# Products of the identity ahead of foreseen TensorE waits, and later steps in the RWKV stream

## The diff under test

A new step `keep_warm(n)` takes a spare bank, and TensorE multiplies the fp32 identity by itself n times into it; nothing reads the result. It is put in eleven places: before the transposes that open the FFN (44) and the MLP (24); before those of the second and third quarter of the first activation (52 each); at the start of the opened RWKV products (18), behind them (16) and behind the third RWKV product (20); at the first and the last group of the opened output projection (33, 24) and before its fourth product (13); and behind the six q, k, v products of the second block (20).

In RWKV's stream `rw_up` comes four yields behind `rw_shift` for the first token tile and two for the second, where it was one, and `rw_turn` one yield later than before.

```diff
+    def keep_warm(n):
+        bank, free, turn = spare.take()
+        step("keep_warm", n=n, bank=bank, free=free, base_in=base_in)
+        spare.release(turn, tick(s.kept_warm))
...
+    warm_for = {"ffn": 44, "mlp": 24}
     def normed_steps(src, which, key, act, scratch, ready):
...
             turned = tick(s.norm_tr)
+            if pair == 0 and key in warm_for:
+                keep_warm(warm_for[key])
             step("norm_turn", rows=rows, src=in_rows[pair], bank=bank, free=free, base_in=base_in)
...
             if i % (2 * quarter) == (5 if qd == 0 else 0):
                 turns = []
+                if qd in (1, 2):
+                    keep_warm(52)
...
                 step("rw_shift", q=q, u=u, loaded=loaded, v=v)
-                yield
+                for _ in range(4 if t == 0 else 2):
+                    yield
                 (bank,), free, (turn,) = take(1)
...
                 step("rw_mix", q=q, u=u, v=v, ex=ex)
+                yield
                 yield
                 yield
                 yield
...
         for g, parts in enumerate(groups):
             before_group(g)
+            if g in warm:
+                keep_warm(warm[g])
...
     opened(act_a, [RW_CODES, NW, NW], [never], [(0, 1), (2, 3), (4, 5), (6, 7)],
-           lambda quarter: need(f"quarter{quarter}"), park_first)
+           lambda quarter: need(f"quarter{quarter}"), park_first, {0: 18})
+    keep_warm(16)
     step("rw_tables", free=rw_start, loads=[(m.masks[name], ins[f"const_{name}"]) for name in mask_names]
          + [(m.sum_chunk, ins["const_rw_sum_chunk"])])
     rw_parked.append(park.product(act_a, rw_rows, 2 * QC))
+    keep_warm(20)
...
         opened(act_a, [NW, NW, NW], spare.remove(2), [(4, 5), (6, 7), (2, 3), (0, 1)], mixers_done,
-               lambda n, banks, done, turn: residual_epilogue(n, 2, held, last)(banks, done, turn))
+               lambda n, banks, done, turn: residual_epilogue(n, 2, held, last)(banks, done, turn), {0: 33, 3: 24})
+        keep_warm(13)
         product(act_a, KT, NW, residual_epilogue(3, 2, held, last), [4, 5, 6, 7, 2, 3, 0, 1])
...
     qkv_parked = [park.product(act_b, [proj2], j * NW) for j in range(6)]
+    keep_warm(20)
     mods[1] = 5
...
+    def keep_warm(n, bank, free, base_in, **_):
+        w.wait_ge(*base_in)
+        w.wait_ge(*free)
+        for _ in range(n):
+            done = e.matmul(bank[:, 0:P], m.ident[:, :], m.ident[:, :], start=True, stop=True)
+        done.then_inc(s.kept_warm, 1)
```

More of the change, by code:

```diff
@@ L132, in __init__ @@
         self.part_used = sem("part_used")
+        self.kept_warm = sem("kept_warm")
         self.pair_free = [sem(f"pair_free{n}") for n in range(3)]
@@ L1142, in plan_block, with opened @@
     rw_parked = []
-    def opened(act, widths, third_free, groups, before_group, finish):
+    def opened(act, widths, third_free, groups, before_group, finish, warm):
         held = [pairs.take(), pairs.take(), (psum[:, 4:6, :], None, 2)]
@@ L2208, in tensor_program @@
     work = {"products": products, "gate_out": gate_out, "norm_turn": norm_turn,
-            "codes_turn": codes_turn, "rw_up": rw_up, "rw_decay": rw_decay, "rw_turn": rw_turn, "rw_gate": rw_gate,
+            "keep_warm": keep_warm, "codes_turn": codes_turn, "rw_up": rw_up, "rw_decay": rw_decay, "rw_turn": rw_turn, "rw_gate": rw_gate,
             "rw_masked": rw_masked, "rw_level_y": rw_level_y, "rw_level_x": rw_level_x, "rw_rhs": rw_rhs,
```

## The computation

```python
# first block
mod = silu(c) @ w_ada + b_ada                       # sh1, sc1, g1, sh2, sc2, g2
h = rms_norm(x, norm_mix) * (1 + sc1) + sh1
proj = h @ w_in                                     # retention | RWKV | MoBA columns
x = x + g1 * (concat(ret_out, rwkv_out, moba_out) @ w_out)
h = rms_norm(x, norm_ffn) * (1 + sc2) + sh2
x = x + g2 * ((silu(gate) * val) @ w_down)          # val, gate from conv(h @ w_up)
x = rms_norm(x, norm_final)
# second block
h = modulate(x, norm_attn_w, sa, ca)
p = h @ w_in_2                                      # q, k, v | pool input | two gates
mix = (g_a * (heads @ w_a_up) + g_b * (pooled @ w_b_up)) @ w_o
x = x + ga * mix
x = x + gm * square(relu(modulate(x, norm_mlp_w, sm, cm) @ w_ff1)) @ w_ff2
```

## Where the time went without the edit

| | before |
|---|---|
| median of 3 runs | 3146.07 us (3142.31 to 3147.82) |
| profiled execution, its own time | 3149.18 us |
| profiled execution, its span | 3147.3 us |
| mean granted TensorE clock | 0.960 |
| PE (TensorE matmul) busy | 2845.3 us, 90% |
| DVE (VectorE) busy | 2225.7 us, 71% |
| ACT (ScalarE) busy | 1344.4 us, 43% |
| PE waits for rows_in of VectorE, before transposes | 71.1 us, 3 times, longest 44.1 |
| PE waits for w_lo of VectorE, before products | 66.7 us, 26 times, longest 6.5 |
| granted clock and PE busy, 50 to 800 us | clock 0.77 to 1.00; 29.78 to 50.00 us of each 50 |
| granted clock and PE busy, 2450 to 3100 us | clock 1.00; 50.00 us of each 50 |

### One profiled run, no edit

The page is one execution under the profiler, slowest core; times in us unless marked ns, Lnnn a source line. Parts: engine busy times, 40 slices in busy tenths (PEclk is TensorE's granted clock), DMA queues, the critical chain, the costliest instruction groups (busy, mean ns, idle before and its releaser), DMA issues. The chain is left out here.

```text
span 3147.3 us, 32819 instructions
## 1 busy us (share of the span) xinstructions
PE 2845.3 (90%) x12732; PEld 2285.8 (73%) x12732; DVE 2225.7 (71%) x2950; ACT 1344.4 (43%) x1674; POOL 132.8 (4%) x196
## 2 busy tenths in 40 slices
PE   2679989886999998999889998989998999999999
PEld 2568768765787777777667876767876888888887
DVE  6868587666777987888677667776766765555656
ACT  2333243233544444444555445554445444444443
POOL 0020111010000000000000001110000000000000
PEclk9889989888999999999999999999999999999999
DMA  8886476576666765766657985556875765555554
GB/s 346 334 309 228 153 250 210 174 285 242 231 248 236 256 245 217 252 245 235 228 184 263 319 297 195 200 191 241 297 260 199 255 226 187 181 182 186 187 187 147
DMA packets 140251, 732.21 MB, mean 233 GB/s; under 512 B 17408, under 2 KB 19264, under 8 KB 78784
## 3 DMA queue, kind: packets, MB, share of 16 engines
q1 hardware_dynamic: 72384, 504.92, 44.1%
q10 hardware_dynamic: 57280, 189.36, 17.5%
q0 software_dynamic: 10432, 35.83, 3.4%
HBM read 708.57 MB, written 21.47 MB: 232 GB/s over the span
## 5 line engine op out<-in xcount | busy, mean ns | idle before, releaser
L2501 DVE TENSOR_TENSOR w_lo<-raw,w_hi 128x1024 fp32r<-128x1024 f32 (+1 forms) x880 | 1067.6, 1222 | 570.3 <-ACT w_hi L2237 566.5
L2237 ACT ACTIVATE w_hi<-raw 128x1024 fp32r<-128x1024 f32 (+1 forms) x880 | 921.4, 1056 | 908.8 <-PE psum L1913 872.7
L1911 PE MATMUL psum<-w_hi,act_a_hi 128*128 128x512 f32 (+1 forms) x2016 | 834.3, 414 | 87.0 <-DVE w_lo L2501 55.3
L1912 PE MATMUL psum<-w_lo,act_a_hi 128*128 128x512 f32 (+1 forms) x2016 | 812.0, 403 | 0.0
L1913 PE MATMUL psum<-w_hi,act_a_lo 128*128 128x512 f32 (+1 forms) x2016 | 811.8, 403 | 0.0
L1911 PEld LDWEIGHTS psum<-w_hi,act_a_hi 128*128 128x128 f32 x2016 | 391.2, 194 | 192.7 <-DVE w_lo L2501 67.8
L1913 PEld LDWEIGHTS psum<-w_hi,act_a_lo 128*128 128x128 f32 x2016 | 390.3, 194 | 92.0
L1912 PEld LDWEIGHTS psum<-w_lo,act_a_hi 128*128 128x128 f32 x2016 | 391.5, 194 | 83.5
L1911 PE MATMUL psum<-w_hi,act_b_hi 128*128 128x512 f32 x640 | 264.3, 413 | 5.5 <-DVE w_lo L2501 5.5
L1912 PE MATMUL psum<-w_lo,act_b_hi 128*128 128x512 f32 x640 | 257.4, 402 | 0.0
L1913 PE MATMUL psum<-w_hi,act_b_lo 128*128 128x512 f32 x640 | 256.6, 401 | 0.0
(11 more groups left out here) (443 smaller groups left out, 2729.8 us busy)
## 6 DMA issues: line engine op xcount, KB each, us to landing
raw<-w_ff SPq DMA_DIRECT2D x128, 1024.0 KB, 4.8
mod_raw<-w_mod ACTq DMA_DIRECT2D x192, 512.0 KB, 5.4
raw<-w_ffn_up SPq DMA_DIRECT2D x88, 1024.0 KB, 6.3
raw<-w_in SPq DMA_DIRECT2D x80, 1024.0 KB, 6.7
mod_raw<-w_ada ACTq DMA_DIRECT2D x128, 512.0 KB, 4.8
raw<-w_ffn_down SPq DMA_DIRECT2D x44, 1024.0 KB, 5.7
raw<-w_in_moba SPq DMA_DIRECT2D x24, 1024.0 KB, 5.9
x_res<-w_ada SPq DMA_DIRECT2D x16, 1024.0 KB, 7.4
```

The costliest lines, as they stand in the source:

```text
L1911: e.matmul(out, act.hi[:, k0 + k, rows], hi[:, k, :], start=first and k == 0, stop=False)
L1912: e.matmul(out, act.hi[:, k0 + k, rows], lo[:, k, :], start=False, stop=False)
L2237: e.activation(hi, src, ACT.Copy).then_inc(s.w_hi, 1)
L2501: return e.tensor_tensor(out, a, b, op)
```

## A guess before measuring

Where the change acts, TensorE was taken to set the time twice, by waiting and then by running cold products. Terms of 12 + 1 + 6 made about 19 us less: 3127 us, range 3109 to 3144 us.

## On the chip

The kernel now needs 0.84% more time.

The changed kernel takes 3174.09 us (median; 3169.51 to 3185.67) against 3146.95 us for the kernel before, measured beside it: a ratio of 1.0084, interval 1.0063 to 1.0105. It is 27 us slower. The profiled execution spans 3167.6 us, 20.3 us more than before's.

A forecast was written before the change was run, and what follows sets the result against it.

The forecast's parts named there:

- the bursts in the opening: Two bursts of 52 (11.1 us) where TensorE waits for VectorE's modulation rows, which set that stage's end: 0 to 2 us gained.
- Eight places: From the third RWKV product to the MLP's opening, bursts fill waits and the restart behind stays at 2.4 GHz: about 12 us.
- The length of a burst: Fp32 identity products take 0.21 us each: 44 fill 9.4 of 10.84 us, 24 fill 5.1 of 6.48, ending before the data.
- The later steps: Moving rw_up puts 8.4 us of products into the 9.98 us wait for the unit's load; DMA is full, so 6 us.
- their end mostly absorbed: RWKV's and retention's later start is mostly absorbed, since the output projection begins with MoBA's columns; no size given.
- strongest way to the other side: Six stream steps exposed behind the last products: 25 us more against 16 gained, 3155 us; slower by over 0.2%: chance 0.08.
- The cold restart: Behind TensorE's long waits, six to ten products run at 1.2 GHz instead of 2.4, costing 1.5 to 2 us per restart.

## Review

### Why the prediction was wrong

Forecast were 3127 us, 19 us less; measured were 3174 us, 27 us more.

**The main cause: the bursts in the opening.** They were said to lie where TensorE waits anyway, and so to give 0 to 2 us. Alone they cost 15.6 us (3164.98 against 3149.41 us), and taking them out of the changed kernel gave back 10 us (3163.94 against 3174.09), so they are the largest single part of the loss; the other two parts together cost 14.5 us. With two products each instead of 18, 52 and 52 they cost nothing (3148.07 against 3149.27 us). Two things were overlooked. First, the place: the transposes of the second quarter stand in TensorE's order behind one half step of ready products and did not wait at all before, so the first burst of 52 (60.00 us in the changed kernel) stands ahead of ready work, and not at the wait of 13.67 us that began at 71.3 us in the kernel before. The second does stand at that wait, but it needs one of two spare banks, both held until ScalarE has read the last quarter's transposes. With two products each instead of 52 that bank came at 81.08 us and the awaited data at 84.57, so 3.5 us of the wait were left for a burst of 11. Second, the wait was not slack. VectorE's modulation rows stand in its order behind the splits of the weights, and the splits wait for slots that TensorE frees. With the first burst of 52 alone ScalarE, which makes the high parts, waited 16.43 us for TensorE, VectorE stopped for 8.75 us, where it had not stopped before, the transposes behind the 13.67 us wait came 8.6 us later, and the kernel took 7.6 us more.

**Eight places that give 1.5 to 2 us each, 12 us in all.** With these eight bursts alone the kernel took 3153.56 us against 3149.41: nothing gained. The length of a burst was right: one of 44 took 9.99 us, 9.4 were forecast. What failed is the matching of bursts to waits by their length. In the kernel before only three of the eight stand directly at a wait that is long enough for them: 8.70 us before the output projection (33 products), 10.84 us before the FFN (44) and 6.45 us before the MLP (24). By the traces the second gave some 3 us and the third 1.2; behind the first the products led no more than in traces without it. The wait of 6.48 us that was given to the other burst of 24 stands ten half steps behind that burst; it was still 6.16 us. The burst of 13 met a bank that VectorE was still reading: 8.98 us of waiting and 5.25 us of products at the low clock, and of these 14 us some 7 were still missing at the FFN's opening. The burst of 20 behind the third RWKV product ran without any idle time before it, with a ready product behind it. And in the changed kernel as a whole the two restarts that these bursts kept warm when alone ran cold: at the FFN the data came 4.25 us after the burst, at the MLP 1.09 us after it (1.10 us where it stayed warm, so that wait is not the reason, and the reason stays open), and the first products lasted 0.77 and 0.66 us.

**The later steps give 6 us, their end mostly absorbed.** The second half came out near enough: with the later steps alone TensorE was idle for 19.5 us where RWKV ends, against 15.4 before. The wait before RWKV's transposes grew from 2.40 to 12.96 us, but the one before the output projection shrank from 8.70 to 3.15. It is the gain that failed. The wait of 9.98 us for the unit's load before the up products went, as forecast, but VectorE waits for the same load one step earlier (5.38 us, until 219.50 us), and the low part of the weights stands behind that step. So TensorE waited 9.41 us for weights instead, and 2.87 us for the next ones, where the two load waits had been 9.98 and 2.20 us. Alone the later steps took 3152.63 us against 3149.41, no change that can be measured. The prediction's strongest way to the other side was 25 us of RWKV's steps left bare; 4 us of added idle time are what became of it, so it is not what made the kernel slower.

**The cold restart.** The forecast step was that a restart at 1.2 GHz costs 1.5 to 2 us. The prediction's own numbers, six to ten products that start 0.20 us further apart, make 1.2 to 2.0. The one place where a trace shows it nearly by itself, the MLP's opening with the eight bursts alone, gave 1.2 us, so this term was somewhat large, but not what turned the sign. The trace of before has products starting 0.43 us apart behind long waits and 0.23 us apart otherwise. The Trainium skill, TensorE: Matmul & The Clock Gate, Part 1: The HAM clock gate, says that there are only two levels, 1.2 and 2.4 GHz, the lower after idling; the trace agrees, by those spacings. It is the granted clock that misleads as a measure of success: in the stage from 50 to 150 us it rose from 0.83 to 0.91, and at its end (143.7 us in the kernel before) the products were 16.8 us late.

**What stays open.** Apart, the three parts cost 15.6, 4.2 and 3.2 us; the last two taken together cost 14.5 us instead of 7.4, and the opening's bursts cost 15.6 alone but 10 on top of those two. The intervals of single medians, some 4 to 6 us to either side for each part, hardly tell these costs from ones that simply add up, and the runs don't say more. One candidate doesn't bear it out: with the later steps the wait that the burst of 33 was to fill is only 3.15 us, but by 657 us the kernel with both is 0.5 us late and the one with the later steps alone 2.9. What the burst of 18 and the second burst of 52 cost each was not taken apart, and that the burst of 13 costs time net was read from a trace only.

### What to carry to other kernels

Filler work belongs to a wait only if it stands directly before the waiting instruction in the engine's order, if its own buffer is free when the wait begins, and if nothing that is ready stands behind it; find the waits by their neighbours in the order, not by matching lengths. Ask what the awaited engine itself waits for: where it depends on slots that the waiting engine frees, the wait is no slack and moves along with the filler. Before a step is moved away from a late load, look for every other engine that waits for the same load, and for what stands behind that wait. And when traces are laid side by side by one kind of instruction, a lead can be other work that merely moved behind it: compare the idle time as well.

### What the runs showed of the hardware

One plain fp32 matmul of 128 columns with a 128x128 operand leaves two records here and takes 0.23 us at the high clock, by the bursts of 52 and 44 (11.77 and 9.99 us). Behind the wait of 8.98 us 13 of them took 5.25 us, 0.40 us each: filler that starts cold is itself cold filler, and costs nearly twice as much.
